# Seven places of one TensorE schedule moved in a two-layer hybrid decoder step

## The edit

- Each retention state store of ScalarE is issued one block of the unit later, in s5a and s5b.
- The S5 outputs of the second half go from chunk 2 of z to chunk 1, their copies go ahead of the second tanh, and the dt copies on VectorE go one step earlier.
- The SSD columns and values are made within gate0 (before blocks 5, 6 and 7) and weighted by VectorE between its gate0 blocks, not behind gate0.
- The token sums of ssdo, wo and the MLP signal each half twice: t1 and t2 first, then t3 and t4.
- In g, the first S5 block matrix is made before block 1, not before block 0.
- At the start, the input's transposes use more PSUM banks, the vectors' transpose comes before input block 6, and two load issues go behind the input's copies. At the end, TensorE adds up the last squares itself, ahead of the sample transposes, the sample output goes through ScalarE's queue, and the square-root table is fetched earlier.

In the core below, bodies that only move are cut, as are the calls of `token_sums` that change alike.

```diff
+X_BANKS = [0, 1, 2, 3, 4, 6, 7, 3]
+
+
...
-    banks, slots, groups = [("x_drained", b + 5) for b in range(4)], [None] * RING, 0
+    banks, slots, groups = [("x_drained", 1 + max(k for k in range(NB) if X_BANKS[k] == b)) for b in range(4)], [None] * RING, 0
...
-                 hid_ready=UP_CHUNKS, t_up_ready=2, t_hid_ready=4, t_xn_ready=1, t_xc_ready=2, t_m_ready=2, merged=8,
+                 hid_ready=UP_CHUNKS, t_up_ready=4, t_hid_ready=4, t_xn_ready=1, t_xc_ready=4, t_m_ready=4, merged=8,
...
-                sp.wait_ge(y_rows, 3)
-                sp.wait_ge(y_rows_dve, 3)
-                sp.dma_start(t["y_sample"].rearrange("b o d -> (b o) d"), ysam).then_inc(y_out, 16)
...
+                            pe.wait_ge(x_rest, 16)
+                        elif k == 6:
                             prep(0)[0]()
-                            pe.wait_ge(x_rest, 16)
-                        if k >= 4:
-                            pe.wait_ge(x_drained, k - 3)
+                        elif k == 7:
+                            pe.wait_ge(x_drained, 1 + X_BANKS.index(X_BANKS[7]))
                         for tb in range(2):
-                            pe.transpose(banks[k % 4][:, tb * P:(tb + 1) * P], xld[:, tb, k * P:(k + 1) * P], ident)
-                        pe.transpose(banks[k % 4][:, SEQ:TOK], xsld[:, k * P:(k + 1) * P],
+                            pe.transpose(banks[X_BANKS[k]][:, tb * P:(tb + 1) * P], xld[:, tb, k * P:(k + 1) * P], ident)
+                        pe.transpose(banks[X_BANKS[k]][:, SEQ:TOK], xsld[:, k * P:(k + 1) * P],
...
-                        if b == 0:
+                        if b == 1:
...
-                            elif c == 2 and i == M5:
+                            elif c == 1 and i == M4:
...
-                    unit("gate0", xn, before=lambda b: group_means("rn") if b == 1 else None)
-
...
-                    for i in range(4):
+                    def ssd_columns():
+                        pe.wait_ge(s["dt_rows"], 4)
+                        o = open_fill("sc")
+                        for i, r in enumerate((DT_AC, DT_DELTA, DT_DW)):
+                            for tb in range(2):
+                                c = (2 * i + tb) * 16
+                                pe.transpose(o[:, c:c + 16], dts[:, r, tb * P:(tb + 1) * P], ident[0:16, 0:16])
+                        for b in range(NB):
+                            for h2 in range(2):
+                                hd = 2 * b + h2
+                                mm = pe.matmul(o[64 * h2:64 * h2 + 64, 96 + 17 * b:96 + 17 * b + 17],
+                                               ident[0:HEADS, hd:hd + 1].to_broadcast([HEADS, HEAD_DIM]), dts[:, DT_RHS, 0:17],
+                                               start=True, stop=True)
+                        close_fill(mm, "sc")
+
+                    def ssd_values(i):
...
+
+                    def in_gate0(b):
+                        if b == 1:
+                            group_means("rn")
+                        elif b == 5:
+                            ssd_columns()
+                        elif b >= 6:
+                            ssd_values(2 * b - 12)
+                            ssd_values(2 * b - 11)
+
+                    unit("gate0", xn, before=in_gate0)
+
...
-                        elif i == M6 and k % 2 == 0:
-                            layer_wait(pe, lyr, "t_xc_ready", k // 2 + 1)
+                        elif i in (M6, M7) and k % 2 == 0:
+                            layer_wait(pe, lyr, "t_xc_ready", k + 1 + (i == M7))
...
-                        elif i == M6 and k % 2 == 0:
-                            layer_wait(pe, lyr, "t_m_ready", k // 2 + 1)
+                        elif i in (M6, M7) and k % 2 == 0:
+                            layer_wait(pe, lyr, "t_m_ready", k + 1 + (i == M7))
...
-                                elif i == M6 and k % 2 == 0:
-                                    layer_wait(pe, lyr, "t_up_ready", k // 2 + 1)
+                                elif i in (M6, M7) and k % 2 == 0:
+                                    layer_wait(pe, lyr, "t_up_ready", k + 1 + (i == M7))
...
+                    layer_wait(pe, DEPTH - 1, "squares_added", 3)
+                    pe.wait_ge(fin_squares, 4)
+                    for tb in range(3):
+                        rows = SAMPLES if tb == 2 else P
+                        for i in (0, 2, 3):
+                            mm = pe.matmul(banks[2][0:rows, tb:tb + 1], sqb[:, i, tb * P:tb * P + rows], ones[:, 0:1],
+                                           start=(i == 0), stop=(i == 3))
+                    mm.then_inc(fin_filled, 1)
...
-                    pe.wait_ge(fin_sum, 1)
-                    for tb in range(2):
-                        pe.matmul(banks[2][:, tb:tb + 1], sqb[:, 0, tb * P:(tb + 1) * P], ones[:, 0:1],
-                                  start=True, stop=True)
-                    pe.matmul(banks[2][0:SAMPLES, 2:3], sqb[:, 0, SEQ:TOK], ones[:, 0:1], start=True, stop=True)\
-                      .then_inc(fin_filled, 1)
...
+                        elif b == 1:
...
-                        if b > 0:
+                        if b > 0 and n >= 8:
...
+                    keep_outputs(1)
                     z_tanh(1)
-                    keep_outputs(1)
...
+                        left = RET_SAMPLE_AT.get((unit_name, b - 1) if b else ("s5a", 7), 0)
+                        if left and (unit_name, b) != ("s5a", 0):
+                            store_state(left - 1)
...
+                        elif b == 5:
+                            filled(act, "sc")
+                            is_drained(copy(cols, bank("sc")[:, 0:232]), "sc")
+                            load_last_rows()
...
-                    filled(act, "sc")
-                    is_drained(copy(cols, bank("sc")[:, 0:232]), "sc")
-                    load_last_rows()
...
+                        if j == 3:
+                            fetch_sqrt_table()
...
-                load_c(0)
                 for k in range(NB):
-                    if k == 4:
+                    if k == 5:
...
-                    copy(h[:, k, :], banks[k % 4][:, 0:TOK]).then_inc(x_drained, 1)
+                    copy(h[:, k, :], banks[X_BANKS[k]][:, 0:TOK]).then_inc(x_drained, 1)
+                load_c(0)
...
-                        fetch_sqrt_table()
...
-                fetch_sqrt_table()
...
-                act.wait_ge(y_filled, 2)
+                act.wait_ge(y_filled, 1)
...
+                act.wait_ge(y_filled, 2)
                 copy(ysam[:, 0:512], banks[0][0:SAMPLES, :], fin[0:SAMPLES, 6:7]).then_inc(y_rows, 1)
+                act.wait_ge(y_rows, 3)
+                act.wait_ge(y_rows_dve, 3)
+                act.dma_start(t["y_sample"].rearrange("b o d -> (b o) d"), ysam).then_inc(y_out, 16)
...
-                def token_sums(x, ts, half, ready):
+                def token_sums(x, ts, half, lyr, name):
...
+                    V.tensor_tensor(t2, b22, t1, ALU.subtract).then_inc(counted[name], 1)
                     chain.step(V.tensor_tensor(t3, b22, b12, ALU.subtract))
-                    chain.link(V.tensor_tensor(t2, b22, t1, ALU.subtract))
-                    V.tensor_tensor(t4, b21, t2, ALU.subtract).then_inc(ready, 1)
+                    layer_wait(dve, lyr, name, 2 * half + 1)
+                    chain.wait()
+                    V.tensor_tensor(t4, b21, t2, ALU.subtract).then_inc(counted[name], 1)
...
-                        if k == 5:
+                        if k == 4:
...
+                    per_block = cols[:, 96:232].rearrange("p (k n) -> p k n", k=NB)
+
+                    def ssd_values(i):
+                        filled(dve, f"sv{i}")
+                        tb, half = i // 2, i % 2
+                        src = bank(f"sv{i}")[:, :].rearrange("p (a b) -> p a b", a=8)
+
+                        def weight(row):
+                            c = (2 * row + tb) * 16 + 8 * half
+                            return cols[:, c:c + 8][:, :, None].to_broadcast([P, 8, HEAD_DIM])
+
+                        def half_of(dst):
+                            return dst[:, tb, half * 512:half * 512 + 512].rearrange("p (a b) -> p a b", a=8)
+                        V.tensor_tensor(half_of(vtok), src, weight(1), ALU.mult)
+                        is_drained(V.tensor_tensor(half_of(vw), src, weight(2), ALU.mult), f"sv{i}")
+
...
-
-                    drained(dve, "sc")
-                    per_block = cols[:, 96:232].rearrange("p (k n) -> p k n", k=NB)
-                    chain.step(V.tensor_tensor(vs, xc[:, 0:NB, SEQ:TOK], per_block[:, :, 0:8], ALU.mult))
-                    for i in range(4):
...
+                        if k == 5:
+                            drained(dve, "sc")
+                            chain.step(V.tensor_tensor(vs, xc[:, 0:NB, SEQ:TOK], per_block[:, :, 0:8], ALU.mult))
+                        if k in (5, 6):
+                            ssd_values(2 * k - 10)
+                            ssd_values(2 * k - 9)
```

(33 more changed lines are left out.)

## The computation

```python
def mixer_layer(h, pos, s5_h0, ssd_s0, conv_buf, ret_s0, p):
    xn = rmsnorm(h, p['norm1_w'])
    u, z, xbc, dt, q, k, v, g, gates = jnp.split(xn @ p['w_in'], split_at, axis=-1)
    y_s5, s5_last = s5_mixer(u, ...)                    # scan over time, 64 groups
    glu = jax.nn.gelu(y_s5) @ p['w_s5_out']
    y_a = glu[..., :D_MODEL] * jax.nn.sigmoid(glu[..., D_MODEL:])
    xs, bs, cs = jnp.split(causal_conv_silu(xbc, ...), ...)
    y_ssd, ssd_s = chunked_decay_scan(cs, bs, xs * delta, log_a, s0)
    y_b = gated_group_rmsnorm(y_ssd, z, p['ssd_norm_w']) @ p['w_ssd_out']
    y_ret, ret_s = chunked_decay_scan(rotary(q), rotary(k), v, log_gamma, r0)
    y_c = (head_norm(y_ret) * jax.nn.silu(g)) @ p['w_ret_out']
    gate = jax.nn.sigmoid(gates)
    h = h + (gate[0] * y_a + gate[1] * y_b + gate[2] * y_c) @ p['w_out']
    hn = rmsnorm(h, p['norm2_w'])
    h = h + jnp.square(jax.nn.relu(hn @ p['w_mlp_up'])) @ p['w_mlp_down']
```

## The kernel as it stood

| | before |
|---|---|
| median time (3 runs) | 1503.32 us (1500.58 to 1504.88) |
| profiled execution's own time | 1503.1 us |
| its span in the trace | 1501.3 us |
| TensorE (PE) busy | 1461.2 us, 97% |
| VectorE (DVE) busy | 1040.6 us, 69% |
| ScalarE (ACT) busy | 451.1 us, 30% |
| GpSimd (POOL) busy | 484.9 us, 32% |
| chain that ended last | PE 76%, DVE 17%, ACT 2%, ACTq 2% |

### Its profile

How to read it: one execution, slowest core, us unless ns; L and a number is a source line. 1 busy time by engine, 2 the same in 40 slices (tenths; PEclk the granted TensorE clock), 3 DMA queues, 4 the chain that set the end, 5 groups by cost and what they waited for, 6 DMA issues and landing times.

```text
span 1501.3 us, 25480 instructions
## 1 busy us (share of the span) xinstructions
PE 1461.2 (97%) x9910; PEld 1323.3 (88%) x9910; DVE 1040.6 (69%) x2711; ACT 451.1 (30%) x1152; POOL 484.9 (32%) x494
## 2 busy tenths in 40 slices
PE   9999999999999999989999999999999999999997
PEld 7888889888788999989998888997887889999997
DVE  4978997685766967888747649758847768664334
ACT  2124344643343022210011352444524421222001
POOL 0013822021220246655320147020213203476642
PEclk9999999999999999999999999999999999999999
DMA  9533423496476568444444334235944855455551
GB/s 256 166 97 113 143 85 113 130 286 211 129 229 191 169 184 202 142 140 141 141 141 155 126 112 143 91 107 151 314 158 129 260 164 169 155 169 169 169 169 58
DMA packets 294315, 239.39 MB, mean 159 GB/s; under 512 B 31950, under 2 KB 292926, under 8 KB 293966
## 3 DMA queue, kind: packets, MB, share of 16 engines
q1 hardware_dynamic: 209248, 197.49, 42.2%
q10 hardware_dynamic: 84948, 40.29, 10.1%
HBM read 216.90 MB, written 21.12 MB: 159 GB/s over the span
## 4 chain that ended last, share of the span: by engine, by line
PE 76%; DVE 17%; ACT 2%; ACTq 2%; issue 1%; POOL 0%; DMA 0%; DVEq 0%; POOLq 0%
PE psum L687 35%; PE psum L589 31%; PE psum L711 2%; ACT arena L1059 2%; PE psum L766 1%; DVE arena L1741 1%; PE psum L768 1%; DVE arena L1903 1%; DVE arena L1730 1%; PE psum L765 1%; DVE arena L1729 1%; PE psum L655 1%; DVE arena L1987 1%; DVE arena L1722 1%; PE psum L941 1%
## 5 line engine op out<-in xcount | busy, mean ns | idle before, releaser
L687 PE MATMUL psum<-arena 128*128 128x264 f32 x3072 | 700.4, 387 | 3.8 <-ACT arena L1059 3.8
L687 PEld LDWEIGHTS psum<-arena 128*128 128x128 f32 x3072 | 580.7, 190 | 110.2 <-ACT arena L1059 5.0
L589 PE MATMUL psum<-arena 128*128 128x132 f32 x4928 | 565.7, 276 | 12.1 <-DVE arena L1757 6.0
L589 PEld LDWEIGHTS psum<-arena 128*128 128x128 f32 x4928 | 561.7, 190 | 15.4 <-DVE arena L1757 7.4
L1059 ACT ACTIVATE arena<-psum 128x264 f32<-128x264 f32 (+15 forms) x516 | 194.4, 399 | 567.2 <-PE psum L589 242.6
L2355 POOL TENSOR_TENSOR arena<-arena 128x512 f32<-128x512 f32 x80 | 139.5, 1743 | 357.9 <-DVE arena L1755 357.9
L1059 ACT ACTIVATE arena<-arena 128x128 f32<-128x128 f32 (+2 forms) x297 | 107.1, 435 | 75.1 <-DVE arena L2294 28.6
L2357 POOL TENSOR_TENSOR arena<-arena 128x512 f32<-128x512 f32 x80 | 106.9, 1337 | 0.0
L2408 POOL PARTITION_BROADCAST arena<-arena x32 | 43.1, 1348 | 183.1 <-DMA arena<-sample_rows 79.3
L1755 DVE TENSOR_TENSOR arena<-arena 128x512 f32<-128x512 f32 x88 | 71.5, 812 | 43.4 <-PE psum L589 41.1
L1987 DVE SCALAR_TENSOR_TENSOR arena<-arena 128x128 f32<-128x128 f32 x256 | 84.1, 398 | 22.8 <-ACT arena L1059 20.2
(11 more groups left out here) (277 smaller groups left out, 1409.5 us busy)
## 6 DMA issues: line engine op xcount, KB each, us to landing
arena<-in_w_in SPq DMA_DIRECT2D x80, 1024.0 KB, 5.2
arena<-in_w_mlp_up SPq DMA_DIRECT2D x32, 1024.0 KB, 5.5
arena<-in_w_mlp_down SPq DMA_DIRECT2D x32, 1024.0 KB, 5.1
arena<-in_w_s_out SPq DMA_DIRECT2D x16, 1024.0 KB, 5.6
arena<-in_state_ret ACTq DMA_DIRECT2D x16, 512.0 KB, 7.1
out_new_ret_s<-arena ACTq DMA_DIRECT2D x16, 512.0 KB, 7.1
arena<-in_state_ssd ACTq DMA_DIRECT2D x16, 512.0 KB, 5.3
arena<-in_w_ret_out SPq DMA_DIRECT2D x8, 1024.0 KB, 5.2
```

The lines of the kernel that those rows point to most:

```text
L589: mm = pe.matmul(product(i), left[:, k, :], right[:, k, :], start=opens and k == 0 and (single or i in OPENS_BANK), stop=closes and k == 3 ...
L687: mm = pe.matmul(banks[b % 4][:, 0:TOK], ring[:, c, k, (b % 2) * P:(b % 2) * P + P], rhs[:, k, :], start=(k == 0), stop=(k == 7))
```

## On the chip

The kernel now needs 0.67% more time.

| | before | after |
|---|---|---|
| median time | 1503.32 us (1500.58 to 1504.88, 5 runs) | 1511.92 us (1510.38 to 1516.2, 5 runs) |
| profiled execution's own time | 1503.1 us | 1516.03 us |
| its span in the trace | 1501.3 us | 1513.9 us |

The ratio is 1.0067, with an interval of 1.0053 to 1.008: slower by 8.6 us, where 11 us less were forecast. The profiled execution of the changed kernel is one of its two longest, so differences read from the two traces come out a few us larger than those of the medians.

What follows compares the result with a forecast made beforehand. The prediction took TensorE to bound the kernel, busy nearly throughout at the full granted clock. Removed waits summed to 13.7 us, less about 2.7 us for waits reappearing, giving 1492.3 us, range 1487.5 to 1499.0.

Steps and rivals of the forecast that it cites:

- the Toeplitz block one step later in g: In g, making the first S5 block matrix one step later hides a TensorE wait of 1.5 us.
- The other side: SSD values in gate0 and a late dt or S5 store open waits in both layers: about 1505 us; slower 0.04.
- State stores: Retention stage: both waits of the s5a products on ScalarE copies should go, 3.8 us.
- SSD values within gate0: In gate0: score and B transposes that waited for VectorE lose waits of 1.3 and 1.1 us.
- Token sums: Signalling by twos leaves the subtractions and lets M6 go after two: about half of 1.8 us.
- S5 outputs in z: In z, an earlier ScalarE drain for the S5 states gives 2.1 us, and smaller dt waits perhaps half, 0.5 us.
- Start: Kernel start: two load issues leave ScalarE's path ahead of the first input copies, about 1 us.
- End: Kernel end: sample transposes leave the path to the norm, sample store no longer last on one queue, about 1.5 us.

## Afterwards

### Why the prediction was wrong

**The main cause.** The change moved two things in the projection unit g. On TensorE the first S5 block matrix is made one block later, which was meant to hide a wait of 1.5 us. On ScalarE the sixteen copies that take this matrix out of PSUM went from before the drain of g's block 0 (its copy out of PSUM) to behind it; the list of the change names only TensorE's half, the diff has both. In layer 0 that drain waits for VectorE's rotary product until 206.8 us, so the copies, ready to start at 196.5, ran from 207.4 to 214.6. TensorE needed them at 207.5, stood idle for 7.2 us, and its granted clock fell from 1.00 to 0.50 and stayed there until about 239 us. The 48 matmuls of the S5 outputs behind the wait took 20.5 us and not 11.3. With ScalarE's copies alone put back ahead of the drain the kernel took 1496.3 us instead of 1511.9; with the g part alone in the old kernel it took 1519.1 instead of 1503.3. So this part costs 15.6 to 15.9 us, and the change without its flaw is faster by 0.5% (ratio 0.9954, 0.9936 to 0.9973).

**The step that failed** is "the Toeplitz block one step later in g hides 1.5 us" (that block is the first S5 block matrix). It was priced by the wait that it removes on TensorE, and the move of ScalarE's copies that went with it had no entry in the sum. The gain was there in the traces: with the g part put back the wait showed again, 1.6 us. What wasn't looked at was the consumer's program. ScalarE's copies moved past a wait on a third engine, and in the old order they had been hidden inside that very wait (7.1 us of copies from 192.0 on, while the next drain came at 204.2). In the changed kernel ScalarE stood idle for 15.4 us ahead of the drain, and for the last 10.4 of them the copies behind it in its program, 7.1 us of work, were ready to run. The Trainium skill, page "TensorE: Matmul & The Clock Gate", section "Architectural detail: the array is 16× 32×32, not 1× 128×128", says that ScalarE and VectorE take their queues strictly first in, first out; the trace agrees, with 10.4 us in which ready copies stayed behind a drain that wasn't ready.

**The other side was named at the wrong place.** The prediction's way to a slower kernel was new waits in both layers, in gate0 or behind the late dt, that eat the gain and end at 1505 us. What came was one wait, in one layer, in g. And it priced only idle time: a wait was taken to cost its length. Here 7.2 us of idle time were followed by matmuls that took some 11 us longer than before: with TensorE kept busy by 16 useless matmuls during the wait, the clock stayed at 1.00, the outputs took 11.3 us and the kernel 1500.9 us. The Trainium skill, page "TensorE: Matmul & The Clock Gate", section "HAM oscillation — how this bites in real kernels", describes such a pattern for a kernel that waits for its DMAs: the matmuls behind each wait start at the lower clock. The trace agrees, here with a wait for ScalarE: 0.50 was granted behind it, the 1.2 GHz level.

**The other six parts: most waits went, but half came back nearby.** The forecast was 13.7 us of gains less a fifth, 2.7, for waits that reappear a step later. That term was too small: apart from the new wait in g, 16.4 us of waits went in the traces and 9.2 us of new ones came. Without the flaw the kernel gained 7.0 us in one comparison and, with all of g put back, 4.8 in the other. By part:

- State stores: right. The two waits on ScalarE in s5a, 3.8 us, went; 1.1 us came at the start of gate0, in both layers together (none with ScalarE's copies put back, 2.0 with the whole g part put back). Of the old waits the one of 2.2 us, in layer 1, had also cost clock: 0.73 and 0.66 were granted in the 5.5 us behind it, and the 192 matmul records behind it took 44.9 us where in layer 0 they took 43.2.
- SSD values within gate0: right about the waits, smaller in sum. Waits of 1.3, 1.1 and 0.4 us on these values went; a wait of 1.3 us for the group means in gate0 came.
- Token sums: right. 1.8 us became 0.7.
- S5 outputs in z: wrong size. Expected 2.1 + 0.5 us, measured 0.6. Before, TensorE waited 4.8 us in all between z and the retention outputs (2.1 for the S5 drain, 2.4 ahead of the value transposes, 0.3 ahead of the outputs), after it 4.2 (1.2 and 3.0). By the trace the limit is VectorE, which ends its GELU arguments and only then drains the scores that the outputs need. VectorE in the changed kernel, then TensorE behind it:

```profile
297.58 0.43 DVE L2030 SCALAR_TENSOR_TENSOR arena<-arena 128x264 f32<-128x264 f32 x1
298.05 1.02 DVE L2064 TENSOR_TENSOR arena<-psum,arena 128x384 f32<-128x384 f32 x2
```

```profile
298.71 0.67 PE L849 MATMUL psum<-arena 128*128 128x256 f32 x2 [1.52 <-DVE arena L2064]
```

- Start: wrong, a loss and not a gain. Expected 1 us. The two load issues left the path to the input copies, but landed ahead of ScalarE's squares, whose sum comes ahead of the S5 vectors on VectorE. ScalarE in the changed kernel:

```profile
11.16 1.04 ACTq L1120 DMA_DIRECT2D arena<-in_s_c_re  x2
12.25 2.62 ACT L1572 ACTIVATE arena<-arena 128x264 f32<-128x264 f32 x8 [0.70 <-ACT arena L1074]
```

  The squares began at 12.25 us and before at 11.68. TensorE waited 1.9 us for the S5 vectors in u, where before it hadn't, and a wait of 1.2 us at the vectors' transpose went. So the vectors went in at 16.80 us and before at 16.74. But behind the new wait the clock stood at 0.56 and 0.58 from 17 to 21 us, where before it was 1.00 (its low stretch, 0.65 and 0.50, lay from 11 to 15 us). The sum of squares, which comes next in u, started at 22.52 us and not at 20.78, 1.7 us later. In two traces the clock stood at 1.00 all through u; there the sum started at 20.40 with the new start (the changed kernel with 30 useless matmuls in g) and at 20.00 with the old one (the old kernel with the g part alone), still 0.4 later. By the start of v the changed kernel was 2.6 us behind: another 0.9 came from a wait that both kernels have, with a lower clock behind it in one trace only (last section). All this is read from the traces; no run put the loads back.
- End: wrong. Expected 1.5 us, measured 0.1: the transposes of 0.87 us left the path, but TensorE's own sums take 1.49 us and not 0.48, and 11.4 us from the last Strassen matmul to the end stand against 11.5.

In all the changed kernel's waits add up to 32.7 us, as before; without the new one of 7.2 they are 25.5. The gain was there, and one entry ate it, with its clock on top.

### What to carry to other kernels

When a producer is moved, follow its result to the consumer, and read what stands ahead of it in that engine's program: an in-order engine that seems idle may be waiting for a third engine, and work put behind such a wait inherits it. Work that hides inside a consumer's own wait is free where it is, and isn't free one step later. On TensorE a wait should be priced with the slow stretch that may follow it (here 7.2 us of wait cost 15.6), and a run with useless matmuls in the wait separates the two.

### What the runs showed of the hardware

How long the clock stayed low was not expected. In the changed kernel it stayed at 0.50 through 20.5 us in which TensorE shows no idle time, all of it 72-column matmuls, and still at 0.50 from 238 to 239 us, with 0.94 from 239 to 240: it rose some 4 us after the 264-column blocks of g had begun again at 235.2. With the g part alone these blocks began at 232.65 us, and the stretch from 236 to 238 us stood at 0.66. With TensorE kept busy ahead of the outputs, the same 72-column matmuls ran at 1.00 from start to end. In the kernel before, a wait of 3.8 us in the first MLP took the clock to 0.80 and 0.63 in the two stretches of 6 us from 636 to 648 us, and the next one stood at 1.00.

Nor did the same wait always have the same price. Ahead of the first S5 input matrices in layer 0 TensorE waits 2.1 us for VectorE in all seven traces. The kernel before, then the changed kernel:

```profile
66.37 1.97 PE L655 MATMUL psum<-arena 128*128 128x128 f32 x16 [2.13 <-DVE arena L1730]
```

```profile
68.06 3.35 PE L656 MATMUL psum<-arena 128*128 128x128 f32 x16 [2.09 <-DVE arena L1754]
```

Behind it the clock stood at 1.00 in three traces (the kernel before and the two with useless matmuls in g) and at 0.50 to 0.67 over the next 4 us in the other four, where these 16 records took 2.67 to 3.46 us and not 1.97. What decides between the two wasn't settled.
